# From row 256 on five rows of eight are fetched in two halves in place of four, in sixteen buffers

## The chip, the cores and the metric

One core of a Trainium2 chip runs the whole program. The metric is the device time of one execution in microseconds (us). A core has five engines that work side by side, each on its own list of instructions: PE (TensorE, matrix products), DVE (VectorE), ACT (ScalarE), POOL (GpSimd) and SP (SyncE). Data come from HBM into SBUF, the on-chip memory of 128 partitions, through sixteen DMA engines. Here POOL issues the gathers (DMAs whose rows are picked by a list of indices) and SP the plain loads.

## The reference

Two transformer blocks on 512 tokens of width 1024. The change lies in the last part of the second block, a feed-forward layer that picks single rows of two tables of 16384 rows each. Every token picks 16 rows for each of 8 heads:

```python
def peer_ffn(x, w_query, sub_keys, expert_u, expert_v):
    ...
        best, pos = lax.top_k(cand, PEER_TOPK)
        eidx = jnp.take_along_axis(cand_idx, pos, axis=-1)
        g = jax.nn.softmax(best, axis=-1)
        u = jnp.take(expert_u, eidx, axis=0)
        h = jax.nn.gelu(jnp.einsum('thkd,td->thk', u, xb))
        vv = jnp.take(expert_v, eidx, axis=0)
        return jnp.einsum('thk,thkd->td', (g * h.astype(jnp.float32)).astype(xb.dtype), vv)
```

So each token reads 128 rows of u and 128 of v, 4 KB each. Where the product of u and x is far below zero, gelu gives zero and the v row counts for nothing.

## The kernel before

The 512 tokens lie in four blocks of 128, one token to a partition. A **row** n (0 to 511) stands for pick n % 128 of all 128 tokens of block n // 128. In HBM the u and the v of one index lie side by side (`peer_uv`), so a row gathered **whole** is 128 x 2048 floats, 1.0486 MB. For each row:

1. POOL gathers it (line 88) into a buffer `gb`.
2. DVE multiplies the u half by the tokens and adds up (line 150, called the **dot** of the row).
3. ACT takes the gelu, multiplies by the softmax weight and writes a diagonal matrix `diag`.
4. PE multiplies `diag` by the v half and adds to two PSUM banks (eight matmul records a row, called the **sum** of the row). The sum frees the buffer.

From row 256 (`HALVED`) to row 495 (below `WHOLE`) some rows are **split**: their u half is gathered first, and their v half only after the dot, with an index that a mask has moved out of range wherever the dot is -11 or less. Such a gather (line 90) skips those partitions. Rows go in fours, **quads**: DVE makes the masked index of a quad after its four dots (`v_idx`). POOL's list is written by hand: the u parts (or whole rows) of quad g + 2, then the v halves of quad g, then quad g + 3, and so on. The first v half that falls on a place is gathered in full (line 88), all later ones are masked.

Before, rows 0 and 2 of each four are whole, except rows 256 and 384. Thirteen buffers of 8 KB a partition serve: six (`KEPT`) for whole rows, seven (`PAIRED`) for the u half of one split row and the v half of another. A place is given to the next row of its kind in turn (`places`). A u place is free after the dot of its last row, a v place and a whole buffer after the sum; POOL waits for that before it issues:

```python
            if whole(n):
                t, sem, freed = row_at(n)
                if freed is not None:
                    po.wait_ge(freed)
                po.gather(t, I["peer_uv"], at, sem, ("row", n))
```

The sums stand in PE's list beside the dots of later rows (`sums_after`): in the rows of quad g come the whole rows of quad g - 1 and the split rows of quad g - 2. At the end of a block of 128 rows the two banks are joined (`out`: ACT copies, PE adds), DVE adds the result to x (`add`), and PE may begin the next block's sums only after that. Rows 496 to 511 are whole again, and take all buffers in the order in which they come free (`TAIL`).

Of the kernel before, what the change touches and what calls it, by code (L numbers as in the profile page):

```python
# [9 lines left out]
ACT, ALU, AX = mybir.ActivationFunctionType, mybir.AluOpType, mybir.AxisListType  # L10
# [186 lines left out]
def block_program(nc, I, O):  # L197
# [2580 lines left out]
    ROW_BUFFERS = [(t, 0, None) for t in EARLY[2:]] + [(THIRD, 0, ("used", 10)), (EARLY[0], 0, ("used", 13)), (EARLY[1], 0, ("used", 14))]  # L2778
    ROW_BUFFERS += [(t, 172, ("used", TILES + P0 - 1)) for t in MIDDLE]
    ROW_BUFFERS += [(t, GROW, ("used", 2 * TILES - 1)) for t in LATE]  # L2780

    def whole(n):

        return n < HALVED or n % 4 in (0, 2) and n % 128 != 0 or n >= WHOLE

    def quad(g):
        return range(4 * g, 4 * g + 4)
# [9 lines left out]
            held[s] = n  # L2797
        return out, held
    FIRST_AT, first_last = places(range(HALVED), ROW_BUFFERS, "sum")
    KEEP = sorted(range(len(ROW_BUFFERS)), key=lambda s: first_last[s])[:6]  # L2800
    PAIRED = [s for s in range(len(ROW_BUFFERS)) if s not in KEEP]
    KEPT = [(ROW_BUFFERS[s][0], 0, None) for s in KEEP]
    U_PIECES = [(ROW_BUFFERS[s][0][:, 0:1024], 0, None) for s in PAIRED]
    V_PIECES = [(ROW_BUFFERS[s][0][:, 1024:2048], 0, None) for s in PAIRED]
    SPLIT = [n for n in range(512) if not whole(n)]
    U_AT, u_last = places(SPLIT, U_PIECES, "dot", [first_last[s] for s in PAIRED])
    V_AT, v_last = places(SPLIT, V_PIECES, "sum", [first_last[s] for s in PAIRED])
# [111 lines left out]
    def pe_peer(pe):  # L2919
# [5 lines left out]
        for ev in peer_order():  # L2925
# [45 lines left out]
            elif ev[0] == "out":  # L2971
                i = ev[1]
                pe.wait_ge(("crossed", i))
                for r in range(2):
                    to = 1 - r
                    pe.mm(PS[VB[1]][64 * to:64 * to + 64, :], ident[64 * r:64 * r + 64, 64 * r:64 * r + 64],
                          XN[min(i, 2)][64 * r:64 * r + 64, 512:1024], name=("total", i) if r else None)

    def soft_of(ac, i, h):
        g = 8 * i + h  # L2980
# [3 lines left out]
    def ac_peer(ac):  # L2984
# [5 lines left out]
        for ev in peer_order():  # L2990
# [18 lines left out]
            elif ev[0] == "c":  # L3009
                i, h, s = ev[1:]  # L3010
                if s == 20:
                    soft_of(ac, i, h)
            elif ev[0] == "k":
                first, n = ev[1][0], ev[1][-1]
                i, k = first // 128, first % 128
                d = dots[:, i % 2, k:k + n - first + 1]
                ac.wait_ge(("mask", n // 4) if HALVED <= n < WHOLE else ("dot", n))
                ac.act(d, d, ACT.Gelu_apprx_tanh, name=("gelu", n))
            elif ev[0] == "w":
                n = ev[1]  # L3020
                i, k, at = n // 128, n % 128, SUM_AT[n]
                d = dots[:, i % 2, k:k + 1]
                ac.wait_ge(("inv", i, k // 16))
                if HALVED <= n < WHOLE:
                    ac.wait_ge(("mask", n // 4))
                ac.act(d, d, ACT.Copy, scale=soft[:, i % 2, k:k + 1], name=("weight", n))
                if at >= 4:
                    ac.wait_ge(("sum", SUMS[at - 4]))
                ac.act(diag[at % 4], ident, ACT.Copy, scale=d, name=("diag", n))
            elif ev[0] == "out":  # L3030
                i = ev[1]
                ac.wait_ge(("sum", ROW_ENDS[i]), ("dot", 128 * min(i, 2) + 127))
                if i == 3:
                    ac.wait_ge(("total", 2))
                ac.act(XN[min(i, 2)][:, 512:1024], PS[VB[1]], ACT.Copy, name=("crossed", i))

    def dv_choose(dv, i, h):

# [50 lines left out]
        if i >= 2:  # L3089
            w_ = eidx[i % 2][:, 16 * h:16 * h + 16]  # L3090
            if (i, h) != (3, 7):
                w_ = w_[:, 0 if h else 2:16:2]
            was, dv.link = dv.link, None if dv.link is None else dv.n
            dv.ts(w_, w_, 0.5, MUL, name=("eidx", i, h))
            dv.link = was
# [274 lines left out]
```

## Time and profile before

| | us |
|---|---|
| median of three runs (3168.28 to 3170.36) | 3169.34 |
| the profiled execution | 3170.47 |
| its span on the core | 3168.7 |

The profiled execution has its own time, 1.1 us above the median; the span is the part between its first and its last instruction. Times in the trace count from the span's start. The profile's page gives the busy share of each engine over forty slices of the span; the stretch of the change are the rows from 256 on, about 2550 to 3169 us.

### The profile page before, as it was taken

The page shows a single profiled execution, that of the slowest core. Times are in us where ns is not written, and L with a number is a line of the kernel's source. Part 1 is how long each engine was busy: PE and PEld are TensorE (multiplying, and loading weights), DVE is VectorE, ACT ScalarE, POOL GpSimd, SP SyncE. Part 2 cuts the span into 40 slices and gives each one's busy share as a digit, 9 for nine tenths or more (in the row PEclk, how much of TensorE's full clock was granted, in tenths as well). Part 3 has the DMA queues.
Part 4 walks back from the last instruction along what each step waited for, and adds up shares of the span by engine and source line. Part 5 has one row for each costly group of instructions (what it writes and reads, how often), then busy time and mean ns, then how long its engine had stood idle before and what let it go on. Part 6 is the DMA issues. An engine that isn't in the chain of part 4 may idle for free.

```text
span 3168.7 us, 44088 instructions
## 1 busy us (share of the span) xinstructions
PE 2531.0 (80%) x17242; PEld 1258.1 (40%) x17242; DVE 1579.9 (50%) x3581; ACT 1036.7 (33%) x2395; POOL 671.4 (21%) x657
## 2 busy tenths in 40 slices
PE   8999988798988888888878888788868756666666
PEld 6677765385322222222226744343324311111111
DVE  4656655663100100100105466668676677887774
ACT  2533443511000000000004445468544434444443
POOL 0000000000000000000000043334443346665663
PEclk9999998898999999999999998898988877877778
DMA  4311302157999999999995399999999999999998
GB/s 151 105 59 67 123 26 113 54 200 325 427 427 426 427 428 427 427 426 428 427 427 231 116 414 402 419 415 401 399 420 419 420 407 413 412 410 384 413 413 323
DMA packets 146239, 1041.63 MB, mean 329 GB/s; under 512 B 22640, under 2 KB 25584, under 8 KB 60784
## 3 DMA queue, kind: packets, MB, share of 16 engines
q0 software_dynamic: 93024, 517.01, 40.2%
q1 hardware_dynamic: 53008, 521.81, 40.0%
q8 instruction: 136, 2.23, 0.3%
q14 instruction: 71, 0.58, 0.0%
HBM read 1051.58 MB, written 13.37 MB: 336 GB/s over the span
## 4 chain that ended last, share of the span: by engine, by line
DMA 40%; PE 38%; DVE 10%; ACT 6%; issue 4%; POOL 2%; another core or an unknown queue 0%; ACTq 0%; DVEq 0%; SPq 0%; POOLq 0%
PE ps L96 22%; DMA gb<-in_peer_uv,eidx 17%; PE ps_pair L96 14%; DMA ga<-in_eu 8%; DMA gw<-in_eu 7%; DMA gw<-in_ed 5%; DMA ga<-in_ed 3%; DVE gb L150 3%; POOL gb L88 2%; ACT L172 1%; ACT dots L172 1%; PE ps L101 1%; PE ps_pair L101 1%; ACT diag L172 1%; ACT prob L172 1%
## 5 line engine op out<-in xcount | busy, mean ns | idle before, releaser
L96 PE MATMUL ps<-gb,diag 64*64 64x512 f32 x4096 | 658.0, 748 | 371.4 <-ACT diag L172 171.1
L88 POOL DMA_INDIRECT gb<-in_peer_uv,eidx x519 | 544.7, 1049 | 1153.1 <-DVE eidx L130 526.0
L96 PEld LDWEIGHTS ps<-gb,diag 64*64 64x64 f32 x4096 | 155.8, 159 | 802.3 <-issue 358.5
L150 DVE CUSTOM_DVE_ANT_0 gb<-gb,xn 128x1024 f32<-128x1024 f32 x256 | 313.0, 1223 | 186.2 <-DMA gb<-in_peer_uv,eidx 173.9
L150 DVE CUSTOM_DVE_ANT_0 gb<-gb,ps_pair 128x1024 f32<-128x1024 f32 x256 | 311.5, 1217 | 131.0 <-DMA gb<-in_peer_uv,eidx 75.9
L119 DVE TENSOR_TENSOR expert_act<-expert_act,ps_pair 128x512 f32<-128x512 f32 x32 | 22.0, 688 | 524.9 <-PE ps_pair L96 524.4
L96 PE MATMUL ps_pair<-ga,xt 128*64 128x512 f32 x1024 | 231.0, 599 | 41.3 <-DMA ga<-in_eu 33.8
L96 PE MATMUL ps_pair<-gw,xt 128*64 128x512 f32 x992 | 224.9, 602 | 24.4 <-DMA gw<-in_eu 14.9
L172 ACT ACTIVATE dots<-dots 128x1 f32<-128x1 f32 (+2 forms) x320 | 65.1, 203 | 523.3 <-DVE dots L150 279.9
L172 ACT ACTIVATE diag<-cons,dots 128x128 f32<-128x128 f32 x512 | 205.5, 401 | 74.9 <-remote 24.9
L119 DVE TENSOR_TENSOR x<-x,ps 128x512 f32<-128x512 f32 (+1 forms) x77 | 50.7, 663 | 273.5 <-PE ps L96 272.9
L172 ACT ACT_TABLE_LOAD x124 | 159.1, 1283 | 8.1 <-PEq L3363 0.7
L172 ACT ACTIVATE dots<-dots,soft 128x1 f32<-128x1 f32 x512 | 150.8, 294 | 16.7
L96 PEld LDWEIGHTS ps_pair<-ga,xt 128*64 128x64 f32 x1024 | 71.2, 137 | 199.4 <-issue 125.7
L96 PE MATMUL ps<-ga,expert_act_t 128*64 128x512 f32 x512 | 116.2, 598 | 35.1 <-DMA ga<-in_ed 35.1
L96 PEld LDWEIGHTS ps_pair<-gw,xt 128*64 128x64 f32 x992 | 68.6, 138 | 172.8 <-issue 129.0
L96 PE MATMUL ps<-h_hi,wa_hi 128*128 128x512 f32 x312 | 131.2, 420 | 6.3 <-DVE wa_lo L119 5.5
L96 PE MATMUL ps<-gw,expert_act_t 128*64 128x512 f32 x512 | 117.2, 609 | 10.7 <-DMA gw<-in_ed 9.6
L88 POOL DMA_INDIRECT xe<-h_scratch,expert_idx x8 | 7.6, 952 | 552.7 <-PE ps L101 507.3
L90 POOL DMA_INDIRECT gb<-in_peer_uv,eidx x115 | 115.6, 1005 | 38.6 <-issue 37.2
L96 PE MATMUL ps<-h_hi,wa_lo 128*128 128x512 f32 x312 | 122.6, 393 | 0.0
L96 PE MATMUL ps<-h_lo,wa_hi 128*128 128x512 f32 x312 | 122.6, 393 | 0.0
(428 smaller groups left out, 3882.1 us busy)
## 6 DMA issues: line engine op xcount, KB each, us to landing
ga<-in_eu SPq DMA_DIRECT2D x47, 2048.0 KB, 35.5
gw<-in_eg SPq DMA_DIRECT2D x46, 2048.0 KB, 30.7
ring<-in_wt SPq DMA_DIRECT2D x75, 1024.0 KB, 5.4
gw<-in_ed SPq DMA_DIRECT2D x32, 2048.0 KB, 35.5
ga<-in_ed SPq DMA_DIRECT2D x32, 2048.0 KB, 35.6
ga<-in_eg SPq DMA_DIRECT2D x17, 2048.0 KB, 32.4
gw<-in_eu SPq DMA_DIRECT2D x16, 2048.0 KB, 35.5
gb<-in_peer_uv,eidx POOLq DMA_INDIRECT x634, 17.6
```

What stands on the lines that cost most here:

```text
L88: self.e.indirect_dma_start(out, None, table, at).then_inc(s, 16)
L90: self.e.indirect_dma_start(out, None, table, at, bounds_check=last, oob_is_err=False).then_inc(s, 16)
L96: i = self.e.matmul(out, l, r, start=st, stop=sp, skip_group_check=True)
L101: i = self.e.transpose(out, in_, ident[0:in_.shape[0], 0:in_.shape[0]])
L119: self.done(self.e.tensor_tensor(o, a, b, op), name)
L150: self.done(self.e.tensor_tensor_reduce(out=o, in0=a, in1=b, scale=scale, scalar=start, op0=o0, op1=o1, accum_out=acc), name)
L172: self.done(self.e.activation(o, a, f, **k), name)
```

## The change

Of each eight rows from 256 to 495 the rows 0, 3 and 6 are whole and the other five split: 90 whole and 150 split in place of 118 and 122. Three more buffers are used from row 256 on, in memory that earlier stages held: `gb13` and `gb14` (free once the scores of block 1 are computed) and `gb15` (free once the last tokens are normalised). Whole rows keep six buffers, four of the old and `gb13` and `gb14`; split rows get ten u and ten v places, the other nine old buffers and `gb15`. The scratch tile of the joining at a block's end is `XN[1]` for blocks 2 and 3, since `gb15` lies on the tile that was used.

```diff
+    ROW_BUFFERS += [(M(f"gb{13 + k}", 4096 + 2048 * k, 2048), HALVED, ("score_ps", 1, 7)) for k in range(2)]
+    ROW_BUFFERS += [(M("gb15", 14336, 2048), HALVED, ("xn3g", 3))]
 
     def whole(n):
 
-        return n < HALVED or n % 4 in (0, 2) and n % 128 != 0 or n >= WHOLE
+        return n < HALVED or n % 8 in (0, 3, 6) or n >= WHOLE
...
-    KEEP = sorted(range(len(ROW_BUFFERS)), key=lambda s: first_last[s])[:6]
+    KEEP = sorted(range(13), key=lambda s: first_last[s])[:4] + [13, 14]
     PAIRED = [s for s in range(len(ROW_BUFFERS)) if s not in KEEP]
...
-                          XN[min(i, 2)][64 * r:64 * r + 64, 512:1024], name=("total", i) if r else None)
+                          XN[min(i, 1)][64 * r:64 * r + 64, 512:1024], name=("total", i) if r else None)
...
-                ac.wait_ge(("sum", ROW_ENDS[i]), ("dot", 128 * min(i, 2) + 127))
+                ac.wait_ge(("sum", ROW_ENDS[i]), ("dot", 128 * min(i, 1) + 127))
...
-                w_ = w_[:, 0 if h else 2:16:2]
+                w_ = w_.rearrange("p (a b) -> p a b", b=8)[:, :, 0:8:3]
```

POOL's list after row 384, before the change: the gathers of rows 398 and 399, the v halves of 389 and 391, then row 400 and on. 128x2048 is a whole row, 128x1024 a half, L90 a masked v half; `pe_peer` is a wait for a sum (or, for the first use of a place, another PE event), `dve_peer` one for `v_idx`.

```order
L88 DMA gb12_249<-in_peer_uv,eidx1_227 128x2048 [waits pe_peer]
L88 DMA gb3_240<-in_peer_uv,eidx1_227 128x1024
L90 DMA gb5_242<-in_peer_uv,eidx1_227 128x1024 [waits dve_peer]
L90 DMA gb6_243<-in_peer_uv,eidx1_227 128x1024
L88 DMA gb8_245<-in_peer_uv,eidx1_227 128x2048 [waits pe_peer]
L88 DMA gb4_241<-in_peer_uv,eidx1_227 128x1024
L88 DMA gb9_246<-in_peer_uv,eidx1_227 128x2048 [waits pe_peer]
L88 DMA gb5_242<-in_peer_uv,eidx1_227 128x1024
L90 DMA gb0_237<-in_peer_uv,eidx1_227 128x1024 [waits dve_peer]
L90 DMA gb1_238<-in_peer_uv,eidx1_227 128x1024
```

The same place after the change, from row 398 to the v halves of 393 and 394:

```order
L88 DMA gb12_249<-in_peer_uv,eidx1_227 128x2048 [waits pe_peer]
L88 DMA gb6_243<-in_peer_uv,eidx1_227 128x1024
L90 DMA gb9_246<-in_peer_uv,eidx1_227 128x1024 [waits dve_peer]
L90 DMA gb0_237<-in_peer_uv,eidx1_227 128x1024
L90 DMA gb1_238<-in_peer_uv,eidx1_227 128x1024
L88 DMA gb13_250<-in_peer_uv,eidx1_227 128x2048 [waits pe_peer]
L88 DMA gb15_252<-in_peer_uv,eidx1_227 128x1024
L88 DMA gb8_245<-in_peer_uv,eidx1_227 128x1024
L88 DMA gb14_251<-in_peer_uv,eidx1_227 128x2048 [waits pe_peer]
L90 DMA gb2_239<-in_peer_uv,eidx1_227 128x1024 [waits dve_peer]
L90 DMA gb3_240<-in_peer_uv,eidx1_227 128x1024
```

Quad 99 (rows 396 to 399) now ends with one whole row and quad 100 has two; three v halves stand between them in place of two. Row 398 is in `gb12` as before, but its buffer's last row is now 382 (before 386), and row 400 waits for row 384 (before 388).

POOL's list for the last rows, before: rows 496 to 507 with the v halves of 489 to 495.

```order
L88 DMA gb3_240<-in_peer_uv,eidx1_227 128x2048 [waits pe_peer]
L88 DMA gb8_245<-in_peer_uv,eidx1_227 128x2048
L88 DMA gb4_241<-in_peer_uv,eidx1_227 128x2048 [waits pe_peer]
L88 DMA gb9_246<-in_peer_uv,eidx1_227 128x2048
L90 DMA gb6_243<-in_peer_uv,eidx1_227 128x1024 [waits dve_peer]
L90 DMA gb0_237<-in_peer_uv,eidx1_227 128x1024
L88 DMA gb5_242<-in_peer_uv,eidx1_227 128x2048 [waits pe_peer]
L88 DMA gb7_244<-in_peer_uv,eidx1_227 128x2048
L88 DMA gb6_243<-in_peer_uv,eidx1_227 128x2048 [waits pe_peer]
L88 DMA gb10_247<-in_peer_uv,eidx1_227 128x2048
L90 DMA gb1_238<-in_peer_uv,eidx1_227 128x1024 [waits dve_peer]
L90 DMA gb2_239<-in_peer_uv,eidx1_227 128x1024
L88 DMA gb0_237<-in_peer_uv,eidx1_227 128x2048 [waits pe_peer]
L88 DMA gb11_248<-in_peer_uv,eidx1_227 128x2048
L88 DMA gb1_238<-in_peer_uv,eidx1_227 128x2048 [waits pe_peer]
L88 DMA gb12_249<-in_peer_uv,eidx1_227 128x2048
```

And after, rows 496 to 507 with the v halves of 489 to 495:

```order
L88 DMA gb13_250<-in_peer_uv,eidx1_227 128x2048 [waits pe_peer]
L88 DMA gb15_252<-in_peer_uv,eidx1_227 128x2048 [waits pe_peer]
L88 DMA gb8_245<-in_peer_uv,eidx1_227 128x2048 [waits pe_peer]
L88 DMA gb14_251<-in_peer_uv,eidx1_227 128x2048
L90 DMA gb2_239<-in_peer_uv,eidx1_227 128x1024 [waits dve_peer]
L90 DMA gb3_240<-in_peer_uv,eidx1_227 128x1024
L88 DMA gb9_246<-in_peer_uv,eidx1_227 128x2048 [waits pe_peer]
L88 DMA gb0_237<-in_peer_uv,eidx1_227 128x2048 [waits pe_peer]
L88 DMA gb7_244<-in_peer_uv,eidx1_227 128x2048
L88 DMA gb1_238<-in_peer_uv,eidx1_227 128x2048 [waits pe_peer]
L90 DMA gb4_241<-in_peer_uv,eidx1_227 128x1024 [waits dve_peer]
L90 DMA gb5_242<-in_peer_uv,eidx1_227 128x1024
L90 DMA gb6_243<-in_peer_uv,eidx1_227 128x1024
```

Before, row 496 waits for the sum of row 483, 498 for 485, 502 for 489, 506 for 493 and 511 for 498. After, 497 waits for 481, 498 for 482, 500 for 484, 505 for 489, 508 for 492 and 511 for 495: each row of the tail stands three rows further behind the one whose buffer it takes.

## Rows read from the trace of the kernel before

**Rows 1.** The page, its slices of 79.2 us: DMA engines' busy share, and traffic.
```profile
DMA  4311302157999999999995399999999999999998
GB/s 151 105 59 67 123 26 113 54 200 325 427 427 426 427 428 427 427 426 428 427 427 231 116 414 402 419 415 401 399 420 419 420 407 413 412 410 384 413 413 323
```

**Rows 2.** Windows: stretch, length, busy us by engine, granted clock, DMA share, GB/s.
```profile
2400.00:2540.00 140.00, 109.72 (x617) 56.03 (x615) 88.54 (x217) 58.71 (x170) 50.85 (x49) 0.85 1.01 420
2600.50:2854.80 254.30, 157.59 (x916) 40.79 (x908) 203.57 (x558) 104.05 (x279) 162.68 (x168) 0.79 1.02 412
2854.80:2899.70 44.90, 27.01 (x148) 7.53 (x152) 36.39 (x98) 19.22 (x52) 24.50 (x25) 0.73 0.94 366
2899.70:3094.70 195.00, 121.72 (x712) 31.58 (x704) 152.29 (x413) 79.73 (x217) 127.79 (x132) 0.77 1.02 412
```

**Rows 3.** DMA view of 2600.5 to 2854.8: all packets, and POOL's own queue.
```profile
DMA packets 24228, 104.71 MB, mean 412 GB/s; under 512 B 5780, under 2 KB 5780, under 8 KB 17131
...
q0 software_dynamic: 24212, 104.52, 101.8%
```

**Rows 4.** Groups of instructions, 2600.5 to 2854.8: busy, mean ns, idle before.
```profile
L150 DVE CUSTOM_DVE_ANT_0 gb<-gb,ps_pair 128x1024 f32<-128x1024 f32 x110 | 133.8, 1216 | 45.3 <-issue 25.3 <-DMA gb<-in_peer_uv,eidx 18.4
L88 POOL DMA_INDIRECT gb<-in_peer_uv,eidx x112 | 106.6, 952 | 71.8 <-PE ps L96 37.1 <-issue 22.6 <-remote 8.8
L90 POOL DMA_INDIRECT gb<-in_peer_uv,eidx x56 | 56.1, 1002 | 18.2 <-issue 16.8 <-DVE top_s L158 0.6 <-DVE pos L124 0.4
```

**Rows 5.** POOL's timeline: start, length, line; in brackets the idle before.
```profile
2616.04 0.94 POOL L88 DMA_INDIRECT gb<-in_peer_uv,eidx  x1 [0.30 <-issue]
...
2618.59 1.00 POOL L90 DMA_INDIRECT gb<-in_peer_uv,eidx  x1 [0.30 <-issue]
2622.29 0.95 POOL L88 DMA_INDIRECT gb<-in_peer_uv,eidx  x1 [2.70 <-remote]
```

**Rows 6.** Windows round row 384 and at the end; columns as in group 2.
```profile
2860.00:2880.00 20.00, 11.13 (x48) 2.61 (x52) 16.61 (x49) 5.88 (x17) 6.77 (x7) 0.54 0.92 367
2880.00:2900.00 20.00, 13.38 (x84) 4.14 (x80) 15.72 (x43) 10.03 (x25) 14.06 (x15) 0.84 0.93 353
3100.00:3120.00 20.00, 11.29 (x68) 2.73 (x64) 10.77 (x23) 5.98 (x18) 7.03 (x8) 0.81 0.86 330
3120.00:3140.00 20.00, 7.46 (x36) 2.19 (x40) 7.75 (x13) 4.90 (x16) 7.64 (x9) 0.61 0.97 383
3140.00:3158.00 18.00, 17.14 (x106) 5.14 (x100) 9.37 (x16) 10.01 (x31) 4.44 (x5) 0.96 0.90 356
```

**Rows 7.** POOL's timeline round row 384 and at the end: its long waits.
```profile
2880.09 0.94 POOL L88 DMA_INDIRECT gb<-in_peer_uv,eidx  x1 [9.43 <-PE ps L96]
...
3106.39 0.95 POOL L88 DMA_INDIRECT gb<-in_peer_uv,eidx  x1 [9.27 <-PE ps L96]
...
3113.36 0.94 POOL L88 DMA_INDIRECT gb<-in_peer_uv,eidx  x1 [4.76 <-PE ps L96]
...
3125.83 0.94 POOL L88 DMA_INDIRECT gb<-in_peer_uv,eidx  x1 [5.16 <-PE ps L96]
...
3138.51 0.94 POOL L88 DMA_INDIRECT gb<-in_peer_uv,eidx  x1 [5.36 <-PE ps L96]
...
3145.88 0.94 POOL L88 DMA_INDIRECT gb<-in_peer_uv,eidx  x1 [1.47 <-PE ps L96]
```

**Rows 8.** PE's timeline round row 384 and at the end; eight matmuls a row.
```profile
2877.81 8.37 PE L96 MATMUL ps<-gb,diag 64*64 64x512 f32 x56 [1.48 <-DVE x L119]
...
3136.23 11.81 PE L96 MATMUL ps<-gb,diag 64*64 64x512 f32 x80 [8.99 <-DMA gb<-in_peer_uv,eidx]
...
3149.81 13.95 PE L96 MATMUL ps<-gb,diag 64*64 64x512 f32 x64
```

**Rows 9.** DVE's timeline at the end: quad of row 484 done, row 511.
```profile
3093.51 0.16 DVE L130 SCALAR_TENSOR_TENSOR soft<-dots,soft 128x4 f32<-128x4 f32 x1
...
3158.23 1.22 DVE L150 CUSTOM_DVE_ANT_0 gb<-gb,ps_pair 128x1024 f32<-128x1024 f32 x1 [1.25 <-DMA gb<-in_peer_uv,eidx]
```

More of the change, by code:

```diff
@@ L2799, in block_program @@
     FIRST_AT, first_last = places(range(HALVED), ROW_BUFFERS, "sum")
-    KEEP = sorted(range(len(ROW_BUFFERS)), key=lambda s: first_last[s])[:6]
+    KEEP = sorted(range(13), key=lambda s: first_last[s])[:4] + [13, 14]
     PAIRED = [s for s in range(len(ROW_BUFFERS)) if s not in KEEP]
-    KEPT = [(ROW_BUFFERS[s][0], 0, None) for s in KEEP]
-    U_PIECES = [(ROW_BUFFERS[s][0][:, 0:1024], 0, None) for s in PAIRED]
-    V_PIECES = [(ROW_BUFFERS[s][0][:, 1024:2048], 0, None) for s in PAIRED]
+    KEPT = [ROW_BUFFERS[s] for s in KEEP]
+    U_PIECES = [(t[:, 0:1024], first, freed) for t, first, freed in (ROW_BUFFERS[s] for s in PAIRED)]
+    V_PIECES = [(t[:, 1024:2048], first, freed) for t, first, freed in (ROW_BUFFERS[s] for s in PAIRED)]
     SPLIT = [n for n in range(512) if not whole(n)]
@@ L3031, in ac_peer @@
                 i = ev[1]
-                ac.wait_ge(("sum", ROW_ENDS[i]), ("dot", 128 * min(i, 2) + 127))
+                ac.wait_ge(("sum", ROW_ENDS[i]), ("dot", 128 * min(i, 1) + 127))
                 if i == 3:
                     ac.wait_ge(("total", 2))
-                ac.act(XN[min(i, 2)][:, 512:1024], PS[VB[1]], ACT.Copy, name=("crossed", i))
+                ac.act(XN[min(i, 1)][:, 512:1024], PS[VB[1]], ACT.Copy, name=("crossed", i))
     def dv_choose(dv, i, h):
```

## The prediction

> **What bounds the kernel now.** I read the page first, to find the stage, and there the traffic slices [rows 1]: from slice 24 on (1.82 ms) the DMA engines are at 9 tenths or more to the end, at 384 to 420 GB/s, and only the last slice falls to 323. So this stage is bound by the DMA engines or by whoever feeds them. The windows tell which [rows 2]: while only whole rows are gathered the DMA share is 1.01 at 420 GB/s, and in the first long stretch of halves (2600.5 to 2854.8) 1.02 at 412. POOL is busy 162.7 us of those 254.3, DVE 203.6, PE 157.6. A share of 1.0 means that there is no hole to fill; what makes this stretch shorter is fewer bytes, or bytes in cheaper packets. Around row 384 (2854.8 to 2899.7) share and rate fall to 0.94 and 366, and at the end (from 3100) to 0.86 and 330 [rows 6]. There the DMA engines really wait.
>
> **The price of a row.** A whole row is 128 x 2048 floats, 1.0486 MB; at 420 GB/s it takes the engines 2.497 us. The stretch 2600.5 to 2854.8 starts and ends with the masked gathers of two quads 28 apart (56 line-90 gathers, 112 others [rows 4]), so a quad of two whole and two split rows takes 254.3 / 28 = 9.08 us, and a split row (9.08 - 2 x 2.497) / 2 = 2.04 us, all its packets and extra gathers included. The bytes agree with what is skipped: POOL's queue moved 104.52 MB [rows 3]; 56 whole rows are 58.72 and 56 u halves 29.36, which leaves 16.44 for 56 v halves, 0.294 of 0.524 MB each, 56%.
>
> **What is saved.** 28 rows turn from whole to split. The first v half on each place is gathered in full, and there are ten places in place of seven: masked halves go from 115 to 140. Each of these 25 rows saves 2.497 - 2.04 = 0.45 us: 11.3 us. The three more split rows without a mask move the same 1.0486 MB at the rate of the halves, (0.524 + 0.294) / 2.04 = 0.401 MB per us, 2.61 us, and lose 0.11 each: 0.3. Sum **-11.0**. Its lower bound is the mixed rate: if every additional half ran as slowly as 366 GB/s (the worst stretch of rows 2), the split row would be 2.23 us and the gain 6. Its upper bound takes the bytes alone, 25 x 0.230 MB at 412 GB/s, 14.
>
> On this price the Trainium skill has a rule that speaks against the change. DMA: Bandwidth & Descriptors, in "Anatomy of one DMA", gives a gather from POOL a fixed 2.0 us plus its bytes at 436 GB/s. Were that paid one gather after another, the six gathers of a quad would take some 20 us, an estimate by that page, and 28 more gathers would cost 56 us. The trace disagrees for gathers that queue up: the quad takes 9.08 us.
>
> From the rows alone: the bytes of a split row at 420 GB/s would take 0.818 / 0.420 = 1.95 us, so its second gather, its skipped partitions and its smaller packets cost 0.09 us together, and that is in the 2.04. A time per gather that nothing hides gets no chance of its own.
>
> **The hole at row 384.** At the block's end PE holds back all sums until DVE's `add`, which stands after the dot of row 393; it resumes at 2877.81 [rows 8]. POOL meanwhile stands at row 398, whose buffer waits for such a sum, 9.43 us until 2880.09 [rows 7], and two windows of 20 us show shares of 0.92 and 0.93 in place of 1.02 [rows 6]: (0.10 + 0.09) x 20 / 1.02 = 3.7 us lost. After the change the place of `add` is the same (row 393), so PE is held as long. But row 398 now takes the buffer of row 382, which is summed before the hold, and POOL gets on to row 400: one whole row, one u half and three v halves, 2.5 MB or 6 us of traffic, go out during the hold. That covers it: **-3.7** (bounds 0 and -5.0, the latter by rate: 44.9 x (1 - 366 / 412)).
>
> **The tail.** At 3093.67 the quad of row 484 is done on DVE, and the last dot starts at 3158.23 [rows 9]. Between, POOL waits 9.27, 4.76, 5.16, 5.36 and 1.47 us for sums [rows 7], and against 412 GB/s the three last windows lose 20 x (1 - 330 / 412) + 20 x (1 - 383 / 412) + 18 x (1 - 356 / 412) = 7.8 us [rows 6]. After the change each of these rows takes a buffer that is free three rows earlier, 7.5 us of traffic at 2.497 each, as long as most of these waits. Not all comes back. The last v halves (now 492, 493 and 495, before 493 and 495) are issued behind four whole rows, and PE sums in order: before it waits for them until 3136.23, then works off ten rows in 11.81 us and the last eight in 13.95 to the end [rows 8]. With a fuller queue those halves land later relative to the last row, and PE has eleven rows to do behind them. I take half, **-4**; bounds -7.8 and +3 (the DMA hole closes for nothing, and PE begins two or three rows later, at 1.18 us each).
>
> **What costs nothing.** POOL issues 28 more gathers. One takes 0.952 us for line 88 and 1.002 for line 90 [rows 4], with 0.30 us before each [rows 5]. Eight rows need 8 x 1.252 + 4 x 1.302 = 15.22 us before, 7.61 a quad, and 16.53 after, 8.26 a quad. The DMA engines will take (3 x 2.497 + 5 x 2.04) / 2 = 8.85. So POOL keeps a slack of 0.59 us a quad where it had 1.47. This is the cover that grows thin. POOL's real waits, 1.47 a quad, are today mostly for sums, one whole row ahead [rows 4, 5]. After the change six buffers serve 1.5 whole rows a quad, so the whole rows of quad g + 3 wait for those of quad g - 1 and no longer of quad g, and what is left to wait for is `v_idx`, which comes at the DMA engines' own pace. With two quads queued (some 15 us) a gather that is issued a few us late does no harm. DVE has the same dots and one index instruction of the same kind per head; at 203.6 of 254.3 us it goes from 80 to 82%. PE and ACT have the same count of sums. The scratch tile's move changes one wait for an earlier one.
>
> **Sum.** -11.0 - 3.7 - 4 = -18.7. From the profiled 3170.47 that is 3151.8, from the median, 1.1 us lower, 3150.6. I say **3151**.
>
> **Rivals.** *Only the bytes.* The hole at 384 moves on to row 400 and the tail gives nothing, because PE is the last to end: -11, 3158. For it speaks that PE runs almost without a break from 3136.23; against it that POOL's waits there are plainly for buffers. *POOL becomes the bound*, the one on the slow side. If its waits stay as they are, 1.47 us a quad, because each quad must still wait for its `v_idx`, a quad takes 8.26 + 1.47 = 9.73 us against 9.08: 60 x 0.65 = 39 us more, less 7.7 for hole and tail, 3200. It turns slower than before where the unavoidable wait is above 9.08 - 8.26 = 0.82 us a quad. For it: POOL is then at 93% and any wait counts. Against it: at 1.02 the DMA share says that today's waits are back pressure. The Trainium skill, Perfetto Trace Analysis, "What 'DMA-bound' means", names just this second kind, in which the issuing engine's track is solid while the DMA engines are not; the trace before does not show it, since the share of the DMA engines is 1.02. *The gain is eaten at the end.* The additional halves run at the worst rate (-6), the hole stays and the late v halves cost PE 3 us: -3, 3166, no measurable change. *More*: bytes at full rate, hole and tail closed, -14 - 5 - 7.8 = -27: 3142.
>
> **Chances.** Forecast 0.57 (its own range 3147 to 3155), only the bytes 0.19, more 0.06, eaten 0.09, POOL as the bound 0.09. A measurement of this kernel can tell about 0.2%, 6.3 us. Faster than 3163.0: 0.57 + 0.19 + 0.06 = 0.82; within 0.2%: 0.09; slower: 0.09. The range from 3142 to 3162 holds the first three.
>
> **What would show it.** In the profile after: POOL's queue moves some 5.8 MB less; a stretch of 28 quads takes 248 us at a DMA share of 1.02; POOL busy there some 70% of the time, its waits for PE gone and those for DVE grown; no window round row 384 below 1.0; waits of rows 496 to 511 below 3 us each, with the windows there above 400 GB/s. I am wrong if the share in the long stretch falls below 1.0 while POOL shows nothing but its 0.30 us gaps (then it is the bound), or if PE's waits for v halves grow so that DVE and POOL wait for it.

## The result: 0.4% slower

The changed kernel takes 3180.89 us (median of seven runs, 3176.35 to 3188.32), the kernel before 3169.34 (seven runs, 3165.35 to 3170.76): 1.004 times as long, 95% interval 1.003 to 1.0049. The forecast was 3151 and the range ended at 3162, so the sign is wrong. The profiled execution after took 3184.22 us, 3.3 above its median; its span is 3182.4.

The page's slices of 79.6 us, DMA share and traffic, as in [rows 1]:

```profile
DMA  3311302057999999999995399999999999999998
GB/s 150 104 59 62 128 26 113 37 216 321 426 427 427 427 427 427 427 427 428 427 427 226 125 419 404 419 418 385 410 420 420 420 415 410 387 387 357 381 381 326
```

Windows, columns as in [rows 2]; the first is the 28 quads that answer to 2600.5 to 2854.8 before, then its two parts, row 384, and the end:

```profile
2605.90:2872.30 266.40, 143.13 (x928) 39.43 (x923) 202.07 (x568) 107.12 (x288) 177.37 (x182) 0.75 1.01 396
2605.90:2700.00 94.10, 50.62 (x344) 13.31 (x335) 75.82 (x212) 36.63 (x101) 63.65 (x66) 0.78 1.02 410
2700.00:2872.30 172.30, 92.51 (x584) 26.12 (x588) 126.25 (x357) 70.49 (x187) 113.73 (x117) 0.74 1.00 388
2880.00:2900.00 20.00, 12.46 (x71) 4.09 (x71) 14.11 (x36) 8.26 (x22) 9.37 (x10) 0.66 0.74 283
...
3100.00:3120.00 20.00, 10.86 (x72) 2.68 (x72) 12.19 (x25) 7.01 (x22) 13.17 (x14) 0.76 0.98 380
3120.00:3140.00 20.00, 13.01 (x96) 3.64 (x92) 6.56 (x13) 8.76 (x27) 10.96 (x12) 0.76 0.83 305
...
3160.00:3180.00 20.00, 16.83 (x88) 4.97 (x80) 9.02 (x16) 7.38 (x23) 0.00 (x0) 1.00 0.56 231
```

The page's row of POOL's DMA queue (packets, MB, share of the span):

```profile
q0 software_dynamic: 97056, 511.25, 40.0%
```

Groups of POOL's gathers in 2605.9 to 2872.3, as in [rows 4]:

```profile
L88 POOL DMA_INDIRECT gb<-in_peer_uv,eidx x112 | 106.9, 954 | 64.6 <-issue 27.7 <-remote 21.8 <-PE ps L96 8.3
L90 POOL DMA_INDIRECT gb<-in_peer_uv,eidx x70 | 70.5, 1007 | 24.5 <-issue 21.7 <-DVE top_s L158 2.8
```

The bytes fell as predicted (517.01 to 511.25 MB), yet 28 quads take 266.4 us in place of 254.3: 9.51 us each, not 9.08. The share still reads 1.00 to 1.02, but the rate is 388 GB/s after 2700. POOL's time per **octet** (eight rows): 177.37 busy and 182 gaps of 0.30 are 16.57, and the rest of its idle time, 64.6 + 24.5 - 54.6 = 34.5, is 2.46 of **standing** at a semaphore; together 19.03, which is 266.4 / 14. Before, the same sum from [rows 4] is 15.22 + 2.83 = 18.05 of 18.16. Busy and idle time of any engine add up to the stretch, so this sum alone does not say that POOL sets the pace.

Groups of DVE and ACT in the same 28 quads, after the change; `top_s` begins the choice of later rows and waits for ACT's scores, `small` (a reciprocal) for ACT's exponentials:

```profile
L150 DVE CUSTOM_DVE_ANT_0 gb<-gb,ps_pair 128x1024 f32<-128x1024 f32 x113 | 136.7, 1210 | 6.5 <-issue 5.4 <-DMA gb<-in_peer_uv,eidx 1.0
L158 DVE MAX8 top_s<-score 128x8 f32<-128x128 f32 x28 | 8.1, 291 | 20.4 <-issue 16.6 <-ACT score L172 3.8
L138 DVE RECIPROCAL small<-small 128x1 f32<-128x1 f32 x7 | 1.1, 162 | 27.9 <-issue 20.9 <-ACT soft L172 7.0
L172 ACT ACTIVATE diag<-cons,dots 128x128 f32<-128x128 f32 x112 | 45.0, 402 | 127.2 <-remote 92.6 <-PE ps L96 19.8 <-issue 8.2
```

And before, in 2600.5 to 2854.8, with PE's wait for gathered rows, which has no line after the change:

```profile
L158 DVE MAX8 top_s<-score 128x8 f32<-128x128 f32 x27 | 7.8, 289 | 0.0
L138 DVE RECIPROCAL small<-small 128x1 f32<-128x1 f32 x7 | 1.1, 156 | 0.0
L172 ACT ACTIVATE diag<-cons,dots 128x128 f32<-128x128 f32 x109 | 43.8, 401 | 14.6 <-remote 5.1 <-PE ps L96 0.4
PE ps L96 <- DMA gb<-in_peer_uv,eidx: 51.1, 21, 4.0
```

So the wait has moved. Before, DVE stood 45.3 us for rows at its dots [rows 4]. After, it stands only 6.5 us there, but 48.3 us for ACT, and ACT stands 127.2 us at `diag` (14.6 before), nearly all of it for sums (the program has it wait for nothing else there). The rows come in time.

By DVE's timeline the loss comes late: the dot of row 376 starts 0.4 us earlier than before, that of 384 6.9 later, of 448 15.6 later, of 511 14.0 later. Each gather leaves 144 packets in the trace, so its end can be counted off: from issue to last packet it took 10.1 us between 2605 and 2700 (9.5 before), and 5.8 between 2910 and 3090 (9.2 before): the queue ran down. Counted in the same way, rows 408 to 471 still land 8.4 us before their dots start, on average (3.6 before), and v halves 15.2 us before their `diag` is written (2.8 before).

### The profile page after: what moved, and what is told of

It is laid out like the page before. It is cut to its first block, busy times and chain, and to the rows that moved or that the text cites. A ratio compares the mean times of both kernels' runs of the same rounds, so it can differ in the third digit from the quotient of the medians.

```text
span 3182.4 us, 44169 instructions
## 1 busy us (share of the span) xinstructions
PE 2510.0 (79%) x17242; PEld 1258.8 (40%) x17242; DVE 1570.4 (49%) x3579; ACT 1036.6 (33%) x2395; POOL 700.7 (22%) x685
## 3 DMA queue, kind: packets, MB, share of 16 engines
q0 software_dynamic: 97056, 511.25, 40.0%
## 4 chain that ended last, share of the span: by engine, by line
PE 41%; DMA 34%; DVE 9%; ACT 6%; issue 5%; another core or an unknown queue 3%; POOL 1%; ACTq 0%; DVEq 0%; SPq 0%; POOLq 0%
PE ps L96 25%; PE ps_pair L96 15%; DMA ga<-in_eu 14%; DMA gb<-in_peer_uv,eidx 11%; DMA ga<-in_ed 8%; DVE gb L150 3%; ACT L172 1%; ACT diag L172 1%; ACT dots L172 1%; POOL gb L88 1%; PE ps L101 1%; PE ps_pair L101 1%; ACT prob L172 1%; DVE prob L150 0%
## 5 line engine op out<-in xcount | busy, mean ns | idle before, releaser
L96 PE MATMUL ps<-gb,diag 64*64 64x512 f32 x4096 | 633.9, 733 | 396.4 <-ACT diag L172 198.8
L88 POOL DMA_INDIRECT gb<-in_peer_uv,eidx x522 | 548.6, 1051 | 1121.2 <-DVE eidx L130 529.1
L90 POOL DMA_INDIRECT gb<-in_peer_uv,eidx x140 | 140.9, 1006 | 48.8 <-issue 42.1
```

What stands on the lines that cost most here:

```text
L88: self.e.indirect_dma_start(out, None, table, at).then_inc(s, 16)
L90: self.e.indirect_dma_start(out, None, table, at, bounds_check=last, oob_is_err=False).then_inc(s, 16)
L96: i = self.e.matmul(out, l, r, start=st, stop=sp, skip_group_check=True)
```

## The experiments

Theories in the expectations: **L**, late v halves hold PE's sums; **P** and later **Q**, POOL is the bound: its issuing and its standing set the pace; **D**, halves are dear for the DMA engines; **A**, ACT's four `diag` tiles; **S**, PE's sums themselves. The table measures an octet from the dot of row 400 to that of row 480 on DVE's timeline; issuing is POOL's busy time and 0.30 us for each gather, standing the rest. The column of gathers is what the program has for eight rows. POOL runs ahead of DVE by a varying number of rows, so the stretch itself holds 124 gathers before, 129 after, 131 with the empty gather, 120 with one v gather less and 143 with six of eight split. Each line comes from one execution, up to 5.6 us from the kernel's median (0.19 us an octet, over 30), so differences of 0.2 us say nothing.

| kernel | gathers | octet | issuing | standing | ratio to before (95%) |
|---|---|---|---|---|---|
| before | 12 | 18.39 | 15.72 | 2.67 | 1 |
| changed | 13 | 18.96 | 16.46 | 2.50 | 1.004 (1.003 to 1.0049) |
| places alone | 12 | 18.38 | 15.81 | 2.57 | 0.9996 (0.9986 to 1.0006) |
| split alone | 13 | 19.29 | 16.62 | 2.67 | 1.0088 (1.0072 to 1.0105) |
| no v bytes | 13 | 19.67 | 17.09 | 2.57 | 1.0031 (1.0018 to 1.0044) |
| before + empty gather | 13 | 19.20 | 16.70 | 2.50 | 1.007 (1.0056 to 1.0084) |
| one v gather less | 12 | 17.92 | 15.24 | 2.68 | 0.9927 (0.991 to 0.9943) |
| six of eight split | 14 | 21.26 | 18.26 | 3.00 | 1.019 (1.0175 to 1.0206) |
| eight diag tiles | 13 | 18.98 | 16.56 | 2.42 | 1.0044 (1.003 to 1.0058) |
| half the split sums | 13 | 18.80 | 16.56 | 2.24 | 1.0009 (0.9999 to 1.0018) |
| sums a quad later | 13 | 19.81 | 17.09 | 2.72 | 1.0082 (1.0065 to 1.0099) |
| row 6 gathered last | 13 | 20.36 | 17.07 | 3.30 | 1.0082 (1.0068 to 1.0096) |
| seven whole, nine halves | 13 | 18.88 | 16.20 | 2.67 | 1.0091 (1.0074 to 1.0108) |
| seven whole, ten halves | 13 | 20.16 | 16.76 | 3.40 | 1.0103 (1.0087 to 1.0119) |
| six whole, eleven halves | 13 | 19.53 | 16.88 | 2.65 | 1.0031 (1.0019 to 1.0042) |
| one dot in eight from SBUF | 13 | 19.00 | 17.13 | 1.87 | 1.0045 (1.0031 to 1.0059) |
| one in four | 13 | 19.08 | 16.92 | 2.16 | 1.0039 (1.0024 to 1.0053) |
| one in two | 13 | 19.38 | 18.78 | 0.60 | 1.0034 (1.0024 to 1.0044) |
| all from SBUF | 13 | 19.54 | 19.45 | 0.10 | 1.0089 (1.0075 to 1.0103) |
| places alone, one in four | 12 | 18.37 | 16.46 | 1.92 | 0.9997 (0.9987 to 1.0006) |

**The two halves of the change.** First the places without the new pattern (three dots in a diff stand for lines left out):

```diff
-        return n < HALVED or n % 8 in (0, 3, 6) or n >= WHOLE
+        return n < HALVED or n % 4 in (0, 2) and n % 128 != 0 or n >= WHOLE
...
```

> The sixteen places of the change with the old pattern (four of eight rows split): three places alone. Theory L (a loop: a late v half holds the sums behind it on PE, one of these frees the place of a whole row, POOL stands at that row, and the v halves 16 rows later go out late; about 38 us for 16 rows): the loop is as long in rows as after the change, but DMA engines ask 18.2 us for eight rows, so the loop could show here too; 3161 to 3172. Theory P (POOL's own issuing plus a wait it cannot avoid, 16.5 + 2.5 us an octet): POOL issues 15.2 us an octet here, so the stretch keeps 18.2 us and only the hole at row 384 and the tail move: 3161 to 3169. Theory D (a gather of a half costs the DMA engines more than priced): as P. If the three places themselves do the harm, 3175 or more.

3166.76 us. Three places alone change nothing that can be measured. The hole at row 384 stays; at the tail the DMA engines' hole closes. Windows and a POOL row of this run:

```profile
2860.00:2880.00 20.00, 11.77 (x48) 2.60 (x52) 16.27 (x44) 5.88 (x17) 6.92 (x8) 0.61 0.90 365
2880.00:2900.00 20.00, 14.75 (x84) 4.30 (x80) 15.67 (x44) 10.02 (x25) 14.12 (x15) 0.76 0.94 352
...
3120.00:3140.00 20.00, 9.27 (x56) 2.85 (x60) 7.87 (x14) 6.00 (x19) 6.60 (x8) 0.66 1.02 419
3140.00:3160.00 20.00, 19.28 (x112) 5.81 (x104) 10.20 (x17) 9.85 (x31) 0.12 (x1) 1.00 0.48 199
```

```profile
2879.70 0.94 POOL L88 DMA_INDIRECT gb<-in_peer_uv,eidx  x1 [11.25 <-PE ps L96]
```

At the tail the DMA engines stay full to 3140, but PE is then busy for 19.28 of 20 us and ends last: the span is 3.4 us shorter (3165.3), too little to tell in the medians. At row 384 POOL stands no shorter than before (11.25 us against 9.43). Then the pattern without the places:

```diff
-    ROW_BUFFERS += [(M(f"gb{13 + k}", 4096 + 2048 * k, 2048), HALVED, ("score_ps", 1, 7)) for k in range(2)]
-    ROW_BUFFERS += [(M("gb15", 14336, 2048), HALVED, ("xn3g", 3))]
-    KEEP = sorted(range(13), key=lambda s: first_last[s])[:4] + [13, 14]
+    KEEP = sorted(range(13), key=lambda s: first_last[s])[:5]
...
```

> The new pattern (five of eight rows split) with the old thirteen places, five for whole rows and eight for halves. L: the loop has 13 rows in place of 16 for the same latency, so the stretch gets clearly longer than after the change, above 19.5 us an octet: 3200 or more. P and D: an octet stays at 19.0 us and the three places are worth only the hole and the tail: 3180 to 3190.

3195.8 us: the harm is in the split, and the places repay about half of it. The time lies between the two expectations, and the octet of 19.29 does not reach the 19.5 of L.

**Bytes or gathers?** The mask skips all:

```diff
-    NO_GELU, FAR, LEAD = -11.0, 65536.0, 2
+    NO_GELU, FAR, LEAD = 1.0e30, 65536.0, 2
```

> The changed kernel with every entry of the masked v halves skipped (the threshold of the mask is put above all values, so all their weights are zero and the output lacks those rows): the gathers are issued as before, but bring no rows, 1.47 of 7.24 MB less an octet. D: time falls with the bytes, an octet to some 15 to 16.5 us, 3085 to 3115. Q and S: the DMA engines are not what holds an octet at 19.0 us; 3165 to 3182.

```profile
2910.00:3090.00 180.00, 100.14 (x600) 27.19 (x600) 135.87 (x383) 67.92 (x184) 119.16 (x122) 0.77 0.87 304
```

3176.48 us. With a fifth of the traffic gone the share falls to 0.87, and the octet gets no shorter: D falls. In this kernel bytes are worth nothing, whatever their price. (Its sums lack those rows; it leaves work out.)

The kernel before, with one gather more in eight rows that brings nothing (`none` holds an index out of range, `rest` is a tile of no use):

```diff
+                if n % 8 == 7:
+                    po.wait_ge(("none",), *([("void", n - 8)] if n > HALVED + 8 else []))
+                    po.gather(rest, halves, none, "gx", ("void", n), 2 * 16384 - 1)
...
```

The two names are defined in the lines left out.

> The kernel before the change, with one gather more in eight rows that skips all its entries: no byte, no sum and no split row more, thirteen gathers for eight rows in place of twelve. If POOL is the bound from thirteen gathers on: 15.2 + 1.3 + 2.5 = 19.0 us an octet in place of 18.16, 3185 to 3200. If the kernel before is held by the DMA engines and POOL has the 1.47 us a quad of slack that the prediction gave it: 3166 to 3173.

3189.53 us against 3168.32, 21 us more, in the range for POOL as the bound: 0.7 us for each of the 30 empty gathers. POOL's groups in 2910 to 3090 show ten of them at the price of any other, 0.99 us and 0.30 us of gap; the last line is DVE's dots:

```profile
L88 POOL DMA_INDIRECT gb<-in_peer_uv,eidx x76 | 72.9, 959 | 45.4 <-issue 17.7 <-remote 15.8 <-PE ps L96 8.4
L90 POOL DMA_INDIRECT gb<-in_peer_uv,eidx x38 | 38.1, 1002 | 11.6 <-issue 11.6
L90 POOL DMA_INDIRECT rest<-in_peer_uv,none x10 | 9.9, 993 | 3.0 <-issue 3.0
L150 DVE CUSTOM_DVE_ANT_0 gb<-gb,ps_pair 128x1024 f32<-128x1024 f32 x76 | 92.4, 1216 | 31.6 <-DMA gb<-in_peer_uv,eidx 20.9 <-issue 10.1
```

Here the dots do wait for rows (31.6 us), which land 1.8 us before them (3.6 before), and from issue to last packet a gather takes 6.3 us (9.2 before): POOL feeds too slowly. So of the 1.3 us that a gather takes, the kernel before could hide about 0.6 in an octet.

One gather less in the changed kernel:

```diff
-                if not whole(n):
+                if not whole(n) and (n % 8 != 5 or not gated(g)):
                     v_row(n)
...
```

PE does not wait for that v half either (in the lines left out).

> The changed kernel without the masked gather of one v half in eight rows (row 5 of each eight adds what its place held before): POOL issues 1.3 us less an octet, 0.29 MB less. Q: an octet falls by 1.3 us, 3140 to 3150. D: by 0.75 us, 3155 to 3162. S: no change, 3174 to 3183.

3144.65 us, 36 us below the changed kernel (34 when each is taken against its own runs of the kernel before): 1.2 to 1.3 us for each of the 28 gathers that are gone. PE has as many sums as in the changed kernel, so S falls too. It leaves work out, so it is no candidate. POOL's groups in 2910 to 3090, and the dots:

```profile
L88 POOL DMA_INDIRECT gb<-in_peer_uv,eidx x80 | 75.7, 946 | 45.3 <-issue 19.8 <-remote 18.8 <-PE ps L96 6.0
L90 POOL DMA_INDIRECT gb<-in_peer_uv,eidx x40 | 40.7, 1019 | 20.0 <-issue 11.0 <-DVE top_s L158 5.1 <-DVE score L166 3.9
L150 DVE CUSTOM_DVE_ANT_0 gb<-gb,ps_pair 128x1024 f32<-128x1024 f32 x82 | 99.1, 1211 | 8.9 <-issue 4.8 <-DMA gb<-in_peer_uv,eidx 3.8
```

Six of eight:

```diff
-        return n < HALVED or n % 8 in (0, 3, 6) or n >= WHOLE
+        return n < HALVED or n % 8 in (0, 4) or n >= WHOLE
-    KEEP = sorted(range(13), key=lambda s: first_last[s])[:4] + [13, 14]
+    KEEP = sorted(range(13), key=lambda s: first_last[s])[:2] + [13, 14]
...
```

> One step further in the direction of the change: six of eight rows split, sixteen places (four for whole rows, twelve for halves), so fourteen gathers for eight rows in place of thirteen, and some 0.2 MB less. If POOL is the bound (1.25 to 1.30 us of issuing for each gather and 2.5 to 3 us of standing for sums in eight rows, whatever the bytes): an octet of about 20.3 us, 3205 to 3225. If bytes still counted: 3165 to 3182.

3226.91 us, 2 us above the range for POOL as the bound. With 12 (one v gather less), 13 and 14 gathers an octet takes 17.92, 18.96 and 21.26 us, 1.47 to 1.49 us for each gather that falls in the stretch. The time goes with the number of gathers and not with the bytes.

Of the kernels so far, POOL is late with the rows in the one with the empty gather, and in part with the split alone (13.4 us). Between 2910 and 3090 DVE's idle time before its dots is 34.6 us before and 31.6 with the empty gather, but 0.0 in the changed kernel, without v bytes and with six of eight split, and 8.9 with one v gather less. In these four the rows are there, and POOL stands because its places are still taken. By which path the number of gathers makes them longer, no run here shows.

**What is POOL standing for?** Rows of the changed kernel's timelines, of PE, ACT and POOL:

```profile
3036.58 7.15 PE L96 MATMUL ps<-gb,diag 64*64 64x512 f32 x40 [3.22 <-issue]
...
3047.77 0.40 ACT L172 ACTIVATE diag<-cons,dots 128x128 f32<-128x128 f32 x1 [6.39 <-remote]
...
3055.29 0.94 POOL L88 DMA_INDIRECT gb<-in_peer_uv,eidx  x1 [2.47 <-remote]
```

The forty matmuls are the sums of rows 451, 444, 445, 447 and 454. ACT's `diag` waits for that of 444, POOL's gather of row 470 for that of 454 (by the program's order); they go on 4 and 11.6 us after PE's rows end. ACT waited so in the 28 quads:

```profile
ACT diag L172 <- remote: 92.6, 20, 9.1
ACT diag L172 <- PE ps L96: 19.8, 11, 3.6
```

Four runs try one cause each. ACT may run eight sums ahead:

```diff
+    diag += [M(f"diag{4 + i}", 20480 + 128 * i, 128) for i in range(4)]
-                    ac.wait_ge(("sum", SUMS[at - 4]))
+                    ac.wait_ge(("sum", SUMS[at - 4 if at < 260 else at - 8]))
...
```

> The changed kernel with eight diag tiles in place of four from row 256 on, so that ACT may run eight sums ahead of PE before it stands still. Theory A (ACT stands at its diag tiles, brings DVE its scores and exponentials late, and so all dots and v_idx): DVE's waits for ACT vanish and an octet falls to about 17.8 us: 3145 to 3155. L, P and D: ACT's waits are an effect of PE's late sums; an octet stays at 18.8 to 19.0: 3176 to 3182.

3183.2 us, 1 us above the range for the other theories: A, too few tiles, falls. Between 2910 and 3090 ACT's waits for sums at `diag` go from 86 to 13 us, but those for the scores' matmuls, which stand in PE's list among the sums, from 7 to 40, and DVE stands 30 us for ACT as in the changed kernel. So ACT still stands for PE, at another place. PE has less work:

```diff
-                for half in range(2):
+                for half in range(2 if whole(n) else 1):
...
```

> The changed kernel, but PE adds only the first half of each split row's v (the second half's two multiplications of that row are left out, so the output is incomplete). Theory S (PE is what everything waits for: a sum takes it 2.2 to 2.4 us at the clock it is granted, 19.0 us for eight): 31% less of this work, an octet falls to 17.8 us or less, 3135 to 3150. Theory Q (POOL is the bound: 16.5 us of issuing an octet and 2.5 us of standing at a whole row whose place comes free late): PE's work matters only so far as the sum of that whole row comes earlier: 3150 to 3178. Theory D (halves cost the DMA engines more than priced): no change, 3176 to 3184.

3171.34 us, 1.0009 of before: some 10 us, far from S's range and within Q's. It is most of what the change had cost, so PE's sums have a share in it; the run leaves work out. The sums of split rows come a quad later:

```diff
-        later = [m for m in quad(g - 2) if not whole(m)] if g > HALVED // 4 + 1 else []
+        lag = lambda q: 2 if q % 32 > 29 or q > 121 else 3
+        later = [m for q in (g - 3, g - 2) if q >= HALVED // 4 and q + lag(q) == g for m in quad(q) if not whole(m)]
```

> The changed kernel with the split rows of a quad summed three quads later in place of two (at the end of a block still two), so that the sums of whole rows no longer stand behind v halves that were just issued. L: POOL's waits for whole rows shrink, an octet falls to about 17.8 us: 3145 to 3158. A: PE and so ACT are held less, 3145 to 3160 as well (the run with eight diag tiles tells these two apart). P and D: no change, 3176 to 3184.

3193.55 us, slower than any theory expected. The later sums free the v places later: POOL's masked gathers now wait for sums (8.9 us for PE in 2910 to 3090, nothing in the changed kernel). So this run adds a wait as it takes one away, and does not decide on L by itself; against L stands that after the change PE has no wait that a gather's landing ends. POOL's order:

```diff
             for n in quad(g + LEAD):
-                u_row(n)
+                if n % 8 != 6:
+                    u_row(n)
...
+            for n in quad(g + LEAD):
+                if n % 8 == 6:
+                    u_row(n)
```

> The changed kernel with POOL's order altered: the whole row 6 of each eight, at which POOL stands 2 to 3 us for the sum of the row 16 before, is gathered behind the quad's other rows and the three v halves that now follow it, some 4 to 5 us later. Theory Q1 (POOL is the bound and loses these 2.5 us only because work that could go stands behind the waiting gather): an octet falls to 16.5 to 17.6 us, 3135 to 3150. Theory Q2 (the time from a row's gather to its sum sets the pace, and POOL stands somewhere in any order): 3176 to 3190.

3192.28 us, even above Q2: POOL stands elsewhere, and longer. More places for whole rows, first at the cost of the halves, then with a seventeenth place out of two free half places:

```diff
-    KEEP = sorted(range(13), key=lambda s: first_last[s])[:4] + [13, 14]
+    KEEP = sorted(range(13), key=lambda s: first_last[s])[:5] + [13, 14]
...
+    U_PIECES.append((M("gu_more", 20480, 1024), HALVED, ("xn3g", 3)))
+    V_PIECES.append((M("gv_more", 21760, 1024), HALVED, ("xn3g", 3)))
...
```

> The changed kernel with seven of the sixteen places for whole rows and nine for halves (in place of six and ten), the same rows and bytes. Q: the sum that a whole row waits for is then 18.7 rows back in place of 16, so POOL's 2.5 us of standing an octet mostly go: an octet of 17.0 to 17.8 us, 3140 to 3155. S: POOL's waits move to another place, 3176 to 3184. D: no change, 3176 to 3184.

> The changed kernel with a seventeenth place: seven for whole rows and ten for halves. If POOL stands only for want of a place for whole rows: the standing of 2.5 us an octet falls below 1 us, an octet to 17.2 to 18.0 us, 3140 to 3160. If the time from gather to sum grows with the lookahead, or POOL then stands at halves: 3172 to 3186.

3193.94 and 3202.16 us: Q in this form falls, and both are slower than either side expected, the second the more so although it has more places. In these two, as with the later sums and with row 6 last, dots wait at most 1.3 us for rows between 2910 and 3090, and DVE stands 26 to 47 us for ACT. POOL's waits in 2910 to 3090 of the second are now for the most part at v halves (L90), behind DVE's steps:

```profile
POOL gb L90 <- DVE top_s L158: 11.5, 3, 5.4
...
POOL gb L88 <- PE ps L96: 9.1, 2, 7.8
POOL gb L90 <- DVE soft L130: 6.6, 2, 4.0
```

The control with that place given to the halves (six and eleven):

> The changed kernel with the seventeenth place given to the halves: six and eleven. In the changed kernel POOL hardly ever stands at a half, so nothing changes: 3176 to 3184, by either theory.

3180.23 us, as expected.

**Where the dots read.** From row 256 DVE reads the normed row from PSUM, into other banks of which PE writes its sums. In SBUF:

```diff
+    XF = [M("xn_far", 20480, 1024), rowb]
-            dv.tt(XN[i] if i < 2 else XP[i - 2], XN[i], rowb, MUL, name=("xn3g", i))
+            dv.tt(XN[i] if i < 2 else XF[i - 2], XN[i], rowb, MUL, name=("xn3g", i))
-                dv.ttr(u, u, XN[i] if i < 2 else XP[i - 2], 1.0, 0.0, MUL, ADD, dots[:, i % 2, k:k + 1], name=("dot", n), free=True)
+                dv.ttr(u, u, XN[i] if i < 2 else XF[i - 2], 1.0, 0.0, MUL, ADD, dots[:, i % 2, k:k + 1], name=("dot", n), free=True)
```

> The changed kernel with the normed rows of blocks 2 and 3, which DVE reads for each dot, in SBUF (the places of w_s and row_gain, both free by then) in place of PSUM, into which PE writes its sums at the same time. In the profile PE's sums are seen by ACT and POOL several us after PE's rows end. If DVE's reads of PSUM hold PE's sums back: ACT's waits at diag and POOL's waits for sums shrink, 3145 to 3168. If not: 3176 to 3184.

POOL's groups and ACT's wait for sums in 2910 to 3090:

```profile
L88 POOL DMA_INDIRECT gb<-in_peer_uv,eidx x74 | 92.3, 1247 | 22.6 <-issue 19.8 <-DVE cand L119 1.2 <-DVE soft L124 0.9
L90 POOL DMA_INDIRECT gb<-in_peer_uv,eidx x46 | 52.2, 1135 | 14.0 <-issue 11.9 <-DVE pos L124 0.9 <-DVE top_s L158 0.9
```

```profile
ACT diag L172 <- PE ps L96: 2.2, 2, 1.4
```

3195.24 us: the time went the wrong way, the waits as the theory said. POOL stands for nothing, but a whole row's or u half's gather takes 1.25 us in place of 0.96, and the dots wait for rows again (40.5 us between 2910 and 3090). Slower gathers could alone have given the sums their time, so a part of the dots was moved (`XF[i - 2] if n % 4 == 1 else XP[i - 2]`, and the same with `n % 2` and `n % 8`):

> The changed kernel, where DVE reads the normed row from SBUF for one dot in four from row 256 on, and from PSUM for the others. If its reads of PSUM hold PE's sums back: POOL's standing falls from 2.5 to about 1 us an octet, gathers grow by a quarter of what they grew with all dots in SBUF (0.7 us an octet), an octet of 18.0 to 18.5 us, 3150 to 3172. If not: standing as before and 0.7 us more of issuing, 3185 to 3205.

> The same with one dot in two from SBUF. If the reads of PSUM hold the sums back: no standing left, 1.5 us more of issuing, an octet of 18.0 to 18.4 us, 3152 to 3170. If not: 3195 to 3220.

> The same with one dot in eight from SBUF. If the reads of PSUM hold the sums back: standing falls to some 1.8 us, issuing grows by 0.4 us, 3168 to 3180. If not: 3180 to 3195.

3179.76, 3177.12 and 3180.94 us: the first two as neither side had it, the third just inside the range of "if not", with the standing of the other side. With none, an eighth, a quarter, half and all of the dots in SBUF the standing goes from 2.50 to 1.87, 2.16, 0.60 and 0.10, and issuing grows by about as much (16.46, 17.13, 16.92, 18.78, 19.45). With one in four and the old pattern:

> Sixteen places with the old pattern (four of eight rows split, twelve gathers) and one dot in four from SBUF. The DMA engines ask 18.16 us for eight rows here and POOL some 15.9 with these gathers, so the stretch keeps its pace whatever holds the sums; what can move is the hole at row 384 and the tail: 3158 to 3170.

3166.38 us, 0.9997 (0.9987 to 1.0006) of before. No version that does all the work beat the kernel before by more than can be measured.

## Why the prediction was wrong

**The step that failed** is "What costs nothing": it put 28 more gathers at nothing, with "So POOL keeps a slack of 0.59 us a quad where it had 1.47", and PE and ACT at nothing because their count of sums stays. It took POOL's 1.47 us of waiting a quad for something that would go, since the rows waited for lie further back, and for back pressure from the DMA engines. The waiting stayed: 2.83 us an octet before, 2.46 after, 2.57 when a fifth of the traffic went. In the kernel before, an empty gather in each octet cost 21 us, so of the 2.9 us an octet that the prediction counted as slack only about 0.6 could be used (1.3 less 0.7, an estimate from that run).

**What the changed kernel waits for** is the other half of that step. In 28 quads DVE's waits for rows fell from 45.3 to 6.5 us, and its waits for ACT grew from nothing to 48.3; ACT's idle time at `diag` grew from 14.6 to 127.2. PE's sums are signalled late, ACT and POOL stand for them, and DVE for ACT. More `diag` tiles give nothing back, because ACT then stands at scores that PE makes; less work for PE gives most of it back.

**The rival "POOL becomes the bound"** had the sign, and POOL's waits as they are: 8.28 + 1.23 = 9.51 us a quad stands near its 9.73, and lies beyond its turning point of 0.82 us of waiting. Its reason is not borne out: it has POOL wait for `v_idx`, which is 2.8 of the 34.5 us, while most are for sums, and the rows are not late. Its 3200 was too high, because the waiting was 1.23 and not 1.47, and no time was lost up to row 376. It got 9 in 100: against it I set the share of 1.02, which tells nothing about what POOL would need.

**Bytes.** The 5.8 MB came out right. Their worth, -11.0, could not show, since after the change the DMA engines are no longer the bound; no run here shows it.

**"With two quads queued (some 15 us) a gather that is issued a few us late does no harm".** Before, a gather took 9.5 us from issue to last packet between 2605 and 2700, so the queue was shorter than that. In the changed kernel the sentence held all the same: the queue ran down to 5.8 us and the dots had their rows.

**The hole at 384.** POOL did get on to row 400 and stood there:

```profile
2891.79 0.95 POOL L88 DMA_INDIRECT gb<-in_peer_uv,eidx  x1 [8.15 <-PE ps L96]
```

That was to be covered by what goes out during the hold, but the queue was short by then: the share from 2880 to 2900 fell to 0.74, below the 0.93 of before. With the places alone nothing was gained either.

**The tail.** From the dot of row 448 to the end of the span it took 164.0 us before, 160.8 with the places alone and 162.1 after the change: 3.2 and 1.9 us of the forecast 4. The size was about right where the DMA hole closed, and half of it came in the changed kernel; both are single executions, and too small for the medians.

**The signs that I named.** The first, a share below 1.0 while POOL shows only its 0.30 gaps, did not come: the share stayed at 0.99 to 1.02, and POOL stood as well. The Trainium skill, Perfetto Trace Analysis, "What 'DMA-bound' means", has the kind in which the issuing engine's track is solid. The trace agrees in part at most: gathers and gaps fill 16.57 of 19.03 us, and the rest is waiting. The second, DVE and POOL waiting for PE, did come, but not through v halves: PE's waits that end with a gathered row went from 51.1 us to none.

**Open** is why the sums are late, why a gather more makes the octet longer where the rows are in time, and why POOL stands 2.2 to 3.4 us an octet in every kernel whose dots all read PSUM, whatever the order and the places. That reading PSUM holds the sums back is made likely by the waits of ACT; that it sets the pace is not shown, because what the standing gave back the longer gathers took.

## What to carry to other kernels

A share of 1.0 says that the DMA engines have no holes, not that the engine that issues has slack: treat its wait as slack only if a run without the supposed cause loses it. An empty gather is a cheap probe for that. And before calling the issuing engine the bound, look at the consumer: here its dots stopped waiting for rows while the time still grew. Splitting a transfer to save bytes pays only as long as a gather more is free; here one more cost 0.7 us in the kernel before, and one less gave 1.2 to 1.3 in the changed one, against 0.45 us that the prediction, and no run, gave for the saved 0.23 MB.

## What the runs showed of the hardware

- **The DMA share hides a short queue.** Between 2910 and 3090 it is 0.99 at 381 GB/s after, 1.02 at 413 before. The median 8 KB packet is even shorter (309 against 313 ns), but 9.5% of them take over 350 ns, 0.2% before: stretched packets count as busy. The time from issue to last packet tells the two apart, 5.8 against 9.2 us.
- **PE's sums are signalled late, and in bursts, while DVE reads PSUM.** Of PE's semaphore updates in the trace from 2605 to 3095, 66 of 203 follow the one before by under 0.2 us (before the change 49 of 201), though a sum takes PE over a microsecond; with an eighth, a quarter, half and all of the dots in SBUF it is 56 of 206, 52 of 215, 29 of 209 and 3 of 179; and from 1900 to 2540, where they read SBUF anyway, 1 of 310. PE's rows do not show it: they end some us earlier, 4 and 11.6 in the rows above. A dot does not simply shut the signals out: 41% of the updates after the change fall while one runs, and dots take 51% of the time. With the empty gather it is 77 of 202, so the number of gathers may count too. The mechanism was not tried further.
- **DVE's reads of SBUF lengthen POOL's gathers:** 1247 ns in place of 959 with both inputs of the dot in SBUF, 1131 with one dot in two. The Trainium skill, SBUF — State Buffer, "SBUF: two separate sides", has DVE and GpSimd share a port pair under a lock, and names DVE operations with two SBUF inputs, but only against a GpSimd operation that reads SBUF. That rule fits these rows if a gather counts as one (its indices lie in SBUF); which access of the gather waits, no run here shows.
